# A hybrid decoder layer on eight cores: tables made on chip, a norm row spread by a product, a new order of the weight stream

### Which function is being tuned?

```python
xn = rms_norm(x, norm_gain);  proj = xn @ w_in          # split into q, k, v, gates of all branches
log_a = log_sigmoid(gla_lr @ w_gla_alpha + b_gla_alpha) / 16       # gla_lr has 16 columns (the rank)
gc = cumsum(log_a)                                       # decays between tokens i and j: exp(gc_i - gc_j)
o_a = sum_j<=i (q_i * exp(gc_i - gc_j)) . k_j * v_j      # in chunks of 64 with a carried state
y_a = rms_norm(o_a) * silu(gla_gate)
q, k = rope(rms_norm(.), positions)                      # angle = position * 10000 ** (-j / 32)
y_b = (g0 * attend(q, compressed) + g1 * attend(q, selected) + g2 * attend(q, window)) * silu(nsa_gate)
y_m = attend(rms_norm(mem_q), rms_norm(mk), mv) * silu(mem_gate)
out = x + (sum over branches of sigmoid(merge) * (y @ w_branch)) @ w_out
```

### Which lines change?

- STREAM, LOADS and the four lists of ORDER are new: gqk is mixed with merge pieces, kv12 follows nq undivided, mq and gg come earlier, gv directly after mga, mg later, mk is mixed with mg and za. zm and out stay last.
- decay_sums and causal are no longer read. GpSimd makes them with iota, compares and affine_select (past_table, level_table, causal_table), from the core's one-hot columns in masks.
- The rotary row and the four norm vectors are read as one row on one partition, into the buffer of loga; a product with a row of ones spreads them over 128 partitions (spread) and VectorE copies them out (spread_out).
- The rank product of gg is four products of 64 tokens, each on a column tile of its own, in place of one of 256 tokens; lr_out copies four parts.
- For the own and level columns of the decay sum the two token halves are first added, weighted by which half holds the core's tokens (own_decay); one product replaces two for those columns.
- warm_up adds 4 products of the identity, whose results nobody reads, before the first piece: one after vec_turn, three after xo_sum.

```diff
@@ -62,13 +62,12 @@
 SLOT = 1072

 STREAM = """
-    mgb*1 kv0*4 mgb*6 gqk*8 mgb*1 nq*6 kv12*1 nq*1 kv12*1 nq*1 cmp0*4 kv12*2 ng*1 kv12*1 ng*1 kv12*2 ng*1 kv12*1 ng*5
-    mg*8 mq*8 gg*8 cmp1*4 mga*8 mgm*6 mk*1 mgm*1 mk*1 mgm*1 gv*1 mk*1 gv*3 mk*1 gv*2 mk*1 gv*2 mk*1 zb*2 mk*1 zb*2 mk*1
-    zb*4 za*8 mv*8 zm*8 out*8
+    mgb*2 kv0*4 mgb*4 gqk*2 mgb*1 gqk*2 mgb*1 gqk*2 mgm*1 gqk*2 mgm*7 nq*8 kv12*8 mq*8 ng*8 gg*8 cmp1*4 cmp0*4 mga*8
+    gv*8 mg*7 mk*1 mg*1 mk*1 za*1 mk*1 za*1 mk*1 za*1 mk*1 za*1 mk*1 za*1 mk*1 za*1 mk*1 za*2 zb*8 mv*8 zm*8 out*8
 """


-LOADS = {"x0": 0, "x1": 0, "rope": 4, "mask": 29, "alpha": 61, "sums": 44, "w2": 34, "mem": 48}
+LOADS = {"x0": 0, "x1": 1, "rope": 2, "mask": 10, "alpha": 51, "w2": 72, "mem": 39}


@@ -90,32 +89,31 @@

 ORDER = {
     "pe": """
-        *1 xt_turn.0 xt_turn.1 xt_turn.2 xt_turn.3 *7 vc_turn.0 *1 vc_turn.1 *3 k_turn.kv0.0 k_turn.kv0.1 *12 gq_turn
-        *10 q_turn cmp_turn.0 *1 kc *1 cs *2 cs_turn *18 k_turn.kv12.0 ng_turn k_turn.kv12.1 *2 s.0 s.1 *2 p_turn.0 s.2
-        pv.0 p_turn.1 s.3 pv.1 p_turn.2 *2 pv.2 p_turn.3 *2 pv.3 *1 mq_turn *7 mt_turn.0 mt_turn.1 alpha.0 alpha.1
-        mt_turn.2 *1 mt_turn.3 *2 decay.0 decay.1 decay.2 decay.3 *3 cmp_turn.1 *2 vc *1 own_att.0 o_cmp own_att.1 *5
-        yb_turn att *2 mixed.a.0 mixed.a.1 *18 ya_turn *11 mk_sum.0 *3 mk_sum.1 *1 ms *2 mp_turn *1 mixed.m.0 mixed.m.1
-        *8 ym_turn *8 acc_turn *8 out_turn
+        *2 spread xt_turn.0 xt_turn.1 xt_turn.2 xt_turn.3 *7 vc_turn.0 vc_turn.1 *2 k_turn.kv0.0 k_turn.kv0.1 *13
+        gq_turn *13 q_turn *21 k_turn.kv12.0 mq_turn *1 k_turn.kv12.1 *2 s.0 s.1 *2 p_turn.0 s.2 pv.0 p_turn.1 s.3 pv.1
+        p_turn.2 ng_turn *1 pv.2 p_turn.3 *2 pv.3 *2 mt_turn.0 mt_turn.1 mt_turn.2 *1 alpha.0 alpha.1 mt_turn.3 *4
+        cmp_turn.1 *1 decay.0 decay.1 decay.2 decay.3 vc *4 cmp_turn.0 *2 own_att.0 *1 own_att.1 kc *3 att cs mixed.a.0
+        mixed.a.1 cs_turn *2 o_cmp *6 yb_turn *4 ya_turn *22 mk_sum.0 *1 mk_sum.1 *1 ms *2 mp_turn *1 mixed.m.0
+        mixed.m.1 *9 ym_turn *8 acc_turn *8 out_turn
 """,
     "act": """
-        x_stat.0 x_stat.1 xt_out.0 xt_out.2 sincos square.kv0.0 square.kv0.1 rstd.kv0.0 vc_turned.0 rstd.kv0.1
-        vc_turned.1 gk_out gate_exp.mgb gq_out square.q rstd.q cmp_out.0 q_turned cmp_gelu.0 cs_exp mem_rstd
-        square.kv12.0 rstd.kv12.0 square.kv12.1 gates_exp gate_exp.ng rstd.kv12.1 gate_exp.mg k_turned.0 k_turned.1
-        s_exp.0 s_exp.1 s_exp.2 s_exp.3 mq_rstd gate_exp.gg lr_out mt_out.0 alpha_log.0 alpha_log.1 mt_out.2 decay_exp.0
-        decay_exp.1 decay_exp.2 decay_exp.3 cmp_out.1 cmp_gelu.1 gate_exp.mga gate_exp.mgm go_rstd mk_copy mk_square.0
+        x_stat.0 x_stat.1 xt_out.0 sincos xt_out.2 square.kv0.0 square.kv0.1 rstd.kv0.0 vc_turned.0 rstd.kv0.1
+        vc_turned.1 gate_exp.mgb gk_out gq_out gate_exp.mgm square.q rstd.q q_turned mem_rstd square.kv12.0 rstd.kv12.0
+        square.kv12.1 mq_rstd rstd.kv12.1 k_turned.0 k_turned.1 gates_exp gate_exp.ng s_exp.0 s_exp.1 s_exp.2 s_exp.3
+        gate_exp.gg lr_out mt_out.0 mt_out.2 alpha_log.0 alpha_log.1 cmp_out.1 cmp_gelu.1 decay_exp.0 decay_exp.1
+        decay_exp.2 decay_exp.3 cmp_out.0 cmp_gelu.0 gate_exp.mga cs_exp go_rstd gate_exp.mg mk_copy mk_square.0
         mk_square.1 mk_rstd.0 mk_rstd.1 ms_exp ym_out acc_out out_copy
 """,
     "dve": """
-        x_norm.0 x_norm.1 xt_out.1 xt_out.3 angles rope.kv0.0 rope.kv0.1 finish.kv0.0 finish.kv0.1 k_low.0 k_low.1
-        gk_low gq_low gk_own masks_copy rope.q finish.q kc_out cs_max cs_sum cs_turned mem_norm.0 mem_norm.1 rope.kv12.0
-        finish.kv12.0 rope.kv12.1 gate_out.ng finish.kv12.1 gate_out.mg ng_out s_max.0 s_max.1 p_turned.0 s_max.2
-        p_turned.1 s_max.3 p_turned.2 p_turned.3 mq_scale mq_out gate_out.gg mt_out.1 alpha_min.0 alpha_min.1
-        log_decay.0 mt_out.3 log_decay.1 past_k vc_out own_take.0 o_out own_take.1 yb_out att_out mixed_gain.a.0
-        mixed_gain.a.1 go_out ya_out mk_low ms_max mp_turned mix.a mix.b mixed_gain.m.0 mixed_gain.m.1 mo_out mix.m
-        final
+        x_norm.0 x_norm.1 spread_out angles xt_out.1 xt_out.3 rope.kv0.0 rope.kv0.1 finish.kv0.0 finish.kv0.1 k_low.0
+        k_low.1 gk_low gk_own gq_low rope.q finish.q mem_norm.0 mem_norm.1 rope.kv12.0 finish.kv12.0 rope.kv12.1
+        mq_scale finish.kv12.1 mq_out s_max.0 gate_out.ng s_max.1 p_turned.0 s_max.2 p_turned.1 s_max.3 p_turned.2
+        ng_out p_turned.3 mt_out.1 gate_out.gg alpha_min.0 alpha_min.1 mt_out.3 log_decay.0 log_decay.1 own_decay vc_out
+        past_k own_take.0 own_take.1 kc_out att_out cs_max mixed_gain.a.0 cs_sum mixed_gain.a.1 cs_turned o_out yb_out
+        go_out ya_out gate_out.mg mk_low mix.a ms_max mp_turned mixed_gain.m.0 mixed_gain.m.1 mix.b mo_out mix.m final
 """,
     "pool": """
-        rope_tables cmp_blocks.1 cmp_blocks.0 level_k level_q
+        rope_tables past_table level_table causal_table cmp_blocks.1 cmp_blocks.0 level_k level_q
 """,
 }
...
@@ -271,6 +269,7 @@
         loga = sb("loga", [P, NT, GH * DK])
         share_d = sb("share_d", [P, 2 * GH * LEVELS * TO])
         logt = share_d[:, 0:NT * GH * DK].rearrange("p (t n) -> p t n", t=NT)
+        own_log = logt[:, 0, :]
         lvk, lvq = (share_d[:, n:n + GH * LEVELS * TO].rearrange("p (h l s) -> p h l s", h=GH, l=LEVELS)
                     for n in (0, GH * LEVELS * TO))
@@ -338,14 +337,19 @@
         ident_b = sb("ident_b", [P, P], BF16)
         ones = sb("ones", [P, P])
         masks = sb("masks", [P, NMASK])
-        causal = result[:, :, :].rearrange("p c s -> p (c s)")
+        ahead = result[:, :, :].rearrange("p c s -> p (c s)")
+        place = sb("place", [P, 16])
+        core_first, row_first, past, mine, row = (place[:, a:b] for a, b in ((8, 9), (9, 11), (11, 13), (13, 15),
+                                                                             (15, 16)))
         causal_b, cmask_b = sb("causal_b", [P, SEQ], BF16), sb("cmask_b", [P, NP_], BF16)
         eps, half_pi, ln_scale = sb("eps", [P, 1]), sb("half_pi", [P, 1]), sb("ln_scale", [P, 2])
         vect = sb("vect", [P, 54])
         gain, mgain, gla_gain = vect[:, 0:8], vect[:, 8:16], vect[:, 20:22]
         mqk_gain = sb("mqk_gain", [P, 2])
-        qk_norm = sb("qk_norm", [P, 4, HD])
-        inv, pos_i = sb("inv", [P, HALF]), sb("pos_i", [P, NT + 1], I32)
+        norms = sb("norms", [P, HALF + 4 * HD])
+        inv, qk_norm = norms[:, 0:HALF], norms[:, HALF:].rearrange("p (v d) -> p v d", v=4)
+        norm_row = loga[0:1, 0, 0:HALF + 4 * HD]
+        pos_i = sb("pos_i", [P, NT + 1], I32)
         NPOS = NT + 1
         n_rope, n_ang = 7 * HD, 4 * NPOS * HALF
...
@@ -560,13 +568,13 @@
                 sp.dma_start(pos_i[:, 0:NT], io["positions"][0].rearrange("(t p) -> p t", p=P),
                              allow_slow_non_contiguous=True).then_inc(rope_in, 16)
                 sp.dma_start(pos_i[:, NT:], io["own_positions"].unsqueeze(1)).then_inc(rope_in, 16)
-                sp.dma_start(inv[:, :], io["rope_inv"].partition_broadcast(P)).then_inc(rope_in, 16)
-                sp.dma_start(qk_norm[:, 0, :], io["nsa_q_norm"][0].partition_broadcast(P)).then_inc(rope_in, 16)
-                sp.dma_start(qk_norm[:, 1:4, :], io["nsa_k_norm"][0].partition_broadcast(P)).then_inc(rope_in, 16)
+                sp.dma_start(norm_row[:, 0:HALF], io["rope_inv"].unsqueeze(0)).then_inc(rope_in, 16)
+                sp.dma_start(norm_row[:, HALF:HALF + HD], io["nsa_q_norm"]).then_inc(rope_in, 16)
+                sp.dma_start(norm_row[:, HALF + HD:].rearrange("p (v d) -> p v d", v=3), io["nsa_k_norm"]
+                             ).then_inc(rope_in, 16)

             def mask_load():
                 sp.dma_start(masks[:, :], io["masks"]).then_inc(mask_in, 16)
-                sp.dma_start(causal, io["causal"]).then_inc(mask_in, 16)

             def w2_load():
                 for kind, name in enumerate(("w_cmp_k2", "w_cmp_v2")):
@@ -578,14 +586,11 @@
                 sp.dma_start(neg_row, io["not_past"]).then_inc(alpha_in, 16)
                 sp.dma_start(pick[:, :], io["pick"]).then_inc(alpha_in, 16)

-            def sums_load():
-                sp.dma_start(sums[:, :, :], io["decay_sums"].rearrange("(t p) n -> p t n", p=P)).then_inc(sums_in, 16)
-
             def mem_load():
                 sp.dma_start(memx[:, :, :], io["mem"][0].rearrange("(t p) n -> p t n", p=P)).then_inc(mem_in, 16)

             loads = {"x0": lambda: x_load(0), "x1": lambda: x_load(1), "rope": rope_load, "mask": mask_load,
-                     "w2": w2_load, "alpha": alpha_load, "sums": sums_load, "mem": mem_load}
+                     "w2": w2_load, "alpha": alpha_load, "mem": mem_load}

             sp.dma_start(xot[:, :, :], io["x_own"]).then_inc(xot_in, 16)
@@ -619,6 +624,12 @@
                     k, m = src.shape[0], src.shape[1]
                     ins = pe.transpose(bank[0:m, n * k:(n + 1) * k], src, ident[0:k, 0:k])
                 return ins
+
+            def warm_up(times):
```

(151 more changed lines are left out.)

### What did one profiled run look like?

The page is one execution under the profiler, slowest core; times in us unless marked ns, Lnnn a source line. Parts: engine busy times, 40 slices in busy tenths (PEclk is TensorE's granted clock), DMA queues, the critical chain, the costliest instruction groups (busy, mean ns, idle before and its releaser), DMA issues.

```text
span 267.0 us, 4366 instructions; the slowest of 8 cores (261.7 to 267.0 us)
## 1 busy us (share of the span) xinstructions
PE 225.2 (84%) x1824; PEld 133.8 (50%) x1824; DVE 59.0 (22%) x129; ACT 57.4 (22%) x134; POOL 21.2 (8%) x34
## 2 busy tenths in 40 slices
PE   1599999999679996599999998899987977659753
PEld 1454476643535442156645755677756655228410
DVE  2330440014301005615404236320000101023100
ACT  4513510020302008234307342100100103220000
POOL 3005078000000000000000032000000000000000
PEclk9999889999999999569998899689997999999998
DMA  6989999999999999999999999999999998999960
GB/s 186 265 280 307 320 329 331 320 302 286 285 332 318 336 326 320 335 327 313 330 294 290 308 338 335 336 326 322 347 320 344 299 338 274 319 330 327 338 255 30
DMA packets 27733, 81.54 MB, mean 305 GB/s; under 512 B 3803, under 2 KB 8754, under 8 KB 27715
## 3 DMA queue, kind: packets, MB, share of 16 engines
q1 hardware_dynamic: 27715, 81.27, 94.4%
HBM read 81.13 MB, written 0.13 MB: 304 GB/s over the span
## 4 chain that ended last, share of the span: by engine, by line
PE 49%; DMA 43%; SPq 3%; DVE 2%; issue 1%; ACT 1%; DVEq 0%; ACTq 0%
DMA raw<-in_w_in 21%; DMA raw<-in_w_branch 10%; PE ps L661 9%; DMA raw<-in_w_mem_kv 7%; PE ps L690 6%; PE ps L679 6%; PE ps L685 6%; DMA raw<-in_w_out 6%; PE ps L695 5%; PE ps L620 4%; PE ps L965 3%; PE ps L701 2%; SPq L573 1%; PE ps L758 1%; PE ps L791 1%
## 5 line engine op out<-in xcount | busy, mean ns | idle before, releaser
L661 PE MATMUL ps<-raw,xo 128*32 128x256 f32 x512 | 41.1, 423 | 10.2 <-DMA raw<-in_w_in 10.2
L695 PE MATMUL ps<-xt,raw 128*128 128x256 f32 x128 | 31.3, 400 | 4.9 <-DMA raw<-in_w_mem_kv 4.9
L690 PE MATMUL ps<-raw,xt 128*128 128x512 f32 x64 | 29.3, 603 | 3.0 <-DMA raw<-in_w_in 3.0
L695 PEld LDWEIGHTS ps<-xt,raw 128*128 128x128 f32 x128 | 24.8, 199 | 11.8 <-issue 8.4
L661 PEld LDWEIGHTS ps<-raw,xo 128*32 128x32 f32 x512 | 13.8, 115 | 28.5 <-issue 14.1
L690 PEld LDWEIGHTS ps<-raw,xt 128*128 128x128 f32 x64 | 11.6, 189 | 16.1 <-issue 16.0
L679 PE MATMUL ps<-xt,raw 128*128 128x256 f32 x64 | 16.5, 403 | 0.0
L685 PE MATMUL ps<-raw,xt 128*128 128x512 f32 x32 | 15.6, 649 | 0.0
L679 PEld LDWEIGHTS ps<-xt,raw 128*128 128x128 f32 x64 | 11.9, 196 | 3.0 <-issue 1.7
L993 ACT ACT_TABLE_LOAD x6 | 7.7, 1283 | 22.2 <-DVE csc L1408 10.3
L1599 POOL TENSOR_TENSOR share_b<-share_c,vect 64x480 f32<-64x480 f32 x8 | 10.9, 1365 | 8.5 <-ACT share_c L1061 7.9
(11 more groups left out here) (236 smaller groups left out, 254.8 us busy)
## 6 DMA issues: line engine op xcount, KB each, us to landing
raw<-in_w_in SPq DMA_DIRECT2D x76, 512.0 KB, 18.4
raw<-in_w_branch SPq DMA_DIRECT2D x24, 512.0 KB, 13.7
raw<-in_w_mem_kv SPq DMA_DIRECT2D x8, 1024.0 KB, 19.7
raw<-in_w_in SPq DMA_DIRECT2D x8, 536.0 KB, 17.5
raw<-in_w_in SPq DMA_DIRECT2D x8, 520.0 KB, 19.6
raw<-in_w_out SPq DMA_DIRECT2D x8, 512.0 KB, 12.9
raw<-in_w_cmp_k SPq DMA_DIRECT2D x4, 512.0 KB, 16.3
raw<-in_w_cmp_v SPq DMA_DIRECT2D x4, 512.0 KB, 16.2
```

The source lines that it names most:

```text
L661: ins = pe.matmul(bank[j * TO:(j + 1) * TO, 0:OC], st, w[:, c + j * OC:c + (j + 1) * OC], start=first, stop=last, skip_group_check=True)
L690: ins = pe.matmul(tall_bank(6 * t + b), xt[:, s, t * P:(t + 1) * P], w[:, b * NCOL:(b + 1) * NCOL], start=first, stop=last)
L695: ins = pe.matmul(o, w[:, m * P:(m + 1) * P], xt[:, s, :], start=first and m % 2 == 0, stop=last, skip_group_check=True)
```

### What were the times without the change?

| | |
|---|---|
| measured time | 267.96 us (median of 2, 267.69 to 268.22) |
| profiled execution | 269.09 us, its span 267.0 us on the slowest core, 261.7 to 267.0 over the cores |
| busy in the span | PE 225.2 us, DVE 59.0, ACT 57.4, POOL 21.2 |
| moved by DMA | 81.54 MB, mean 305 GB/s; 27733 packets, 3803 of them under 512 B |
| granted TensorE clock, core 0 | 0.940 of full speed (mean) |
| small loads | k norm 96.0 KB, q norm 32.0 KB, rotary row 16.0 KB, each broadcast to 128 partitions; masks 54.0 KB |
| first step of the angles (DVE L1244) | starts at 18.27 us, after 3.30 us idle for qk_norm<-in_nsa_k_norm |
| SyncE's longest wait for a slot | 7.6 us (L537 for PE ps L679) |
| request to landing of a weight piece, medians | 12.9 us (w_out) to 19.7 us (w_mem_kv) |
| last weight products | start at 262.78 us |

### What did the forecast say?

The prediction took the transfers to bound the kernel: 268.0 us less 2.3 for 0.74 MB of bytes, 1.0 for the head's small broadcast rows and 0.2 for a late dip gives 264.5 us, range 261.3 to 267.6.

### What happened to the run time?

Run time went down by 1.4%.

The changed kernel takes 264.64 us (median of 11, 264.06 to 267.88) against 268.79 us (median of 10). The ratio is 0.9856, with a 95% interval of 0.9829 to 0.9884: 0.0144 x 268.8 = 3.9 us faster; the two medians differ by 4.2 us. The ratios of this document leave out executions in the chip's slower state, such as the one of 267.88 us here, in which four cores had a granted clock of 0.81 to 0.83, and they are not quotients of the medians.

The account below looks back on a forecast made before the run.

Parts of the forecast that it names:

- The bound: Whole kernel: the transfers set the end, DMA engines at 1.00 busy from 30 to 60 us, TensorE working 225.2 of 267 us.
- The price of the tables: Stream: dropping the 448 KB decay and 128 KB causal tables saves their bytes at 320 GB/s, 1.84 us.
- the term for the head: Head, 2 to 25 us: without the broadcasts' small rows, 1 us is gained beside the saving in bytes.
- the head's loss on core 0: Head, 2 to 25 us: moving 260 and 283 GB/s, below 320, loses 3.2 us; about a third credited to broadcasts.
- The order: Stream at 224 to 228 us: part of a 1 us dip may come back, counted as 0.2 us.
- The feared wait: Decay and attention chain between gg and gv: TensorE waits, the stream stops about 5 us, and the kernel takes 269.5 us.
- GpSimd's fills and the fillers: Table fills on GpSimd, busy only 21.2 us, and filler products in the idle head: none on the chain ending last.
- The tail: End of the stream (mv, zm, out): unchanged, so the last 5 us behind the final weights stay.

### Why was the prediction right, and where it missed?

The main cause of the measured 3.9 us is that 0.74 MB (the two tables and three broadcast loads) left a stream of transfers that sets the end of the kernel, in two parts of like size. With the 576 KB of tables read again, unread, the changed kernel rises from a ratio of 0.9856 to 0.9933, 2.1 us (its two runs were on different chips). With the 144 KB of broadcasts back it rises from 0.9838 to 0.9929, 2.4 us, side by side on one chip. The two undone alone add to 4.5 us, against 3.9 and 4.3 us for the change in two sets of runs; the intervals, about 0.3 to 0.5% to either side of each ratio, cover the difference.

- **The bound held.** The forecast took the transfers as what sets the end; TensorE's 225 of 267 us left room. With 1.84 MB of unread loads in the changed kernel it took 1.0095 of the time before, and 1.25 MB more than the run with the tables cost 4.4 us. Without the filler products TensorE was busy 219 us in place of 223, and the time was the same.
- **The price of the tables was nearly right.** Forecast 576 KB at 320 GB/s, 1.84 us; measured 2.1 us, give or take 1.1, and 3.5 us per MB from there to 1.84 MB of unread loads, where 320 GB/s gives 3.1. By the Trainium skill, DMA: Bandwidth & Descriptors, Specifications, a core gets about 358 GB/s from HBM. The trace stays under it: in stretches of 20 us and more between 30 and 240 us, core 0 of the changed kernel shows 321 to 340.
- **The broadcasts were probably sized too small.** The step that missed is the term for the head: the forecast credited the broadcasts with 0.45 us for their bytes and a third of the head's loss on core 0, 1 us, 1.45 us in all. They cost 2.4 us; by the intervals of the two ratios 1.0 to 3.8, so that the cost is shown and its excess over the forecast is not beyond doubt. Two things were missing. Core 0 was not typical: between 9 and 25 us it moved 283 GB/s, cores 3 and 6 243 and 240; on core 3 the DMA engines were 1.01 busy and moved 57 GB/s for 2 us. And a delay that hits single cores counts in full, as the time is that of the slowest: over all cores the same stretch gained only 1.2 us on the mean with the change. In the kernel before, the two cores with the best rates there, 2 and 7 (309 and 305 GB/s), ended first, at 263.5 and 261.7 us. With the broadcasts back core 6 moved 50, 22 and 110 GB/s in three stretches of 2 us and ended 5.1 us later than the same core without them. By the Trainium skill, DMA: Bandwidth & Descriptors, Why small descriptors are slow (HBM only), a 256-byte descriptor pays about 27% overhead. That would make the 0.45 us about 0.6 us, an estimate; the measured 2.4 us is four times that, and the measurement decides.
- **The order was worth nothing that the runs can tell.** The forecast gave it 0.2 us, from a dip of the flow at 224 to 228 us. With the old order and everything else of the change the kernel has a ratio of 0.9850 against 0.9856, give or take 1 us, too coarse to test 0.2 us. The dip was misread: it was on core 0 alone (230 GB/s, now 343), while the other seven cores moved 312 to 378 GB/s there. The new order brought a dip on all cores at 127 to 135 us (a mean of 282 GB/s against 323), where TensorE frees slots late, and a gain of like size at 60 to 100 us (325 against 316).
- **The feared wait did not come.** The fear was that gv, the last of GLA's projections in the stream, starts too soon after gg, so that TensorE waits for the decay and attention chain between them and the stream stops for 5 us. TensorE's longest wait in that chain was 0.6 us. The flow did dip ahead of that chain, at 127 to 135 us, but there TensorE was at work without a gap and did not wait.
- **GpSimd's fills and the fillers were off the path, as forecast.** GpSimd works 11 us more (32.3 against 21.2), and on the profiled core neither TensorE, VectorE nor ScalarE is seen waiting for its tables. Without the four filler products the changed kernel has 0.9845 beside 0.9838; with them the kernel before has 1.0006. The spread product costs little: TensorE waited 0.3 us for its row, and the angles start at 15.30 us where they stood waiting until 18.27 us.
- **The tail stayed, as forecast.** From the last weight products to the end the slowest core took 4.2 us before (262.78 to 267.0) and 4.9 us after (257.73 to 262.6), but that is a matter of the core: six of the eight cores of the kernel before took 4.7 to 4.9 us, and seven of the changed kernel 4.6 to 4.9. The last section shows where the 0.7 us lie.

The total, 264.5 us forecast and 264.64 us measured, is closer than its terms deserve, and that is luck in part. The forecast gain was 3.5 us, the measured one 3.9 by the ratio and 4.2 by the medians, and the parts undone alone add to 4.5. The forecast started from 268.0 us, the median of two executions, and the median of all ten is 0.8 us higher. A broadcast term about 1 us too small and a starting point 0.8 us too low make up for each other.

### What carries over to other kernels?

Where the DMA share is near 1.00 all through the span, as here, a table that can be computed on an idle engine is worth its bytes at the measured rate, even if that engine works 11 us more. Look for small broadcast transfers in the head first, and look at all cores: the mark is a stretch in which a core moves a fifth of the usual rate or less, whether its DMA engines count as busy (1.01, 57 GB/s) or not (0.15, 22 GB/s), and the worst core sets the time. A dip or a tail read from one core may be that core's alone. In such a kernel a new order of the work can move dips of the flow about without moving the end.

### What did the runs show of the hardware that was not expected?

Transfers that write one row to 128 partitions cost far more here than their bytes, 2.4 us against 0.45 at 320 GB/s, and not on every core. With three of them back in the head (16, 32 and 96 KB), core 6 had a DMA share of 0.28, 0.15 and 0.45 from 11 to 17 us while the queue's next three weight requests took 7.15 us to issue, where four took 2.72 us on the same core of the changed kernel; core 7 lost nothing. In the kernel before, without the changed order, the engines of core 3 were busy at 1.01 and moved 57 GB/s instead. Whether the rows' size, the shared source or the queue does it was not tried.

TensorE's granted clock can sit low through most of a kernel on some cores and not on others that run the same program. With filler products and rank split undone, six cores had means of 0.84 to 0.86, two 0.93 and 0.94, and the first took up to 267.6 us, the second 260.7 and 262.8. What TensorE did before it fell on core 5: it was busy without a gap from 14 us on, and from 24 to 60 us every stretch of 2 us has a mean of 0.81, between its levels of 1.2 and 2.4 GHz. Core 6, on the same die, was just as busy from 14 to 24 us and kept 1.00 up to 60 us. What decides between them is not shown. A low clock does not always cost time: in the kernels with unread loads such cores ended with the others.

In the changed kernel the clock of core 0 was 0.50, the level of 1.2 GHz, through the last products (us, PE, PEld, DVE, ACT and POOL busy, PE clock, DMA share, GB/s):

```profile
246.00:250.00 4.00, 2.28 (x26) 0.93 (x26) 0.85 (x2) 0.37 (x1) 0.00 (x0) 0.90 0.99 341
250.00:254.00 4.00, 2.61 (x24) 0.48 (x24) 0.00 (x0) 0.00 (x0) 0.00 (x0) 0.50 0.89 311
254.00:258.00 4.00, 3.44 (x28) 0.72 (x32) 0.00 (x0) 0.00 (x0) 0.00 (x0) 0.50 0.12 50
```

Ahead of the fall TensorE was busy 2.28 of 4 us, waiting for weights. The products of the last job took 607 ns each there on the mean, against 389 ns on core 0 of the kernel before, whose clock read 1.00 up to 262 us. This did not come with the change. The last eight weight products of the kernel before, on core 0 and on core 5 (start, us, what):

```profile
262.78 0.64 PE L661 MATMUL ps<-raw,acct 128*32 128x256 f32 x8 [0.60 <-DMA raw<-in_w_out]
...
261.76 1.08 PE L661 MATMUL ps<-raw,acct 128*32 128x256 f32 x8 [0.16 <-DMA raw<-in_w_out]
```

Six of its eight cores took 1.08 us for them, two 0.64; in the changed kernel seven took 1.05 to 1.08 and one 0.64. With the two transposes behind them, 0.69 us against 0.44, that is the 0.7 us between a short tail and a long one.
